# Value reads of an attention stage, from SyncE's DMA queue to GpSimd's

## The chip, the cores and the metric

One Trainium2 chip, of which the kernel uses one core. The metric is the device time of one execution in microseconds, as the median of several runs; lower is better. The kernel before takes 4233.45 us (three runs, 4229.98 to 4238.81).

## The reference, cut to what matters

The program is a transformer block with two kinds of attention and a mixture of experts, followed by two layers of a second kind with three kinds of attention each. The change touches only the place where attention reads its inputs from HBM, so this is the part to keep in mind (all float32):

```python
def mla_attention(q, k, v):          # first block, 8 heads, 1024 keys
    s = jnp.einsum('bqhd,bkhd->bhqk', q_blk, k).astype(jnp.float32) * scale
    p = jax.nn.softmax(s, axis=-1).astype(v.dtype)
    return jnp.einsum('bhqk,bkhd->bqhd', p, v)

out_a = mla_attention(q, k, v)                         # first block
out_b = dilated_attention(dq, dk, dv)                  # first block, 8 heads
for l in range(2):                                     # second block, 1280 keys
    oa = diff_attend(qa, ka_all, va_all, lam)          # 4 heads, 2 maps each
    yb = gqa_attend(qb, kb_all, vb_all)                # 6 heads
    yn = neighbourhood_attend(qn, kn, vn, kn_c, vn_c, rpb, rows)   # 6 heads
```

Scores are products of queries q with keys k; a softmax follows; the result is the product of the probabilities with the values v. A value row of one head is 64 floats, 256 bytes, and heads lie side by side in HBM, so one head's values are 1024 (or 1280) separate pieces of 256 bytes.

## The kernel before, in words

The program is a chain of stages with a barrier of all engines between them. Three of the stages are attention, all built by `stage_attention`: `am` (in the trace from 477 to about 930 us), and `aa0` and `aa1` (from 2275 and from 3517 us). In the trace the two `aa` stages share the name `aa`.

Inside a stage the work is cut into **units**, a unit being a pair of heads: 8 of them in `am` (4 with the operands `q_mla`, `k_mla`, `v_mla`, then 4 dilated ones), 10 in each `aa` (4 pairs of maps, 3 grouped, 3 near). A unit is 8 or 10 tiles of 128 queries. For each tile TensorE makes the scores (L1101), VectorE their maximum (L1180 or a custom instruction), ScalarE the exponentials (L1230), TensorE transposes them (L1112), ScalarE and VectorE copy the transposes out (L1218, L1188), and TensorE multiplies them with the values (L1131). Another transpose and a scaling by VectorE (L1168) end a tile, and SyncE stores it (L1072) from one of six buffers.

The inputs of a unit lie in one half of a tensor `op` with two halves: unit u uses half u % 2. There are two kinds of inputs. **Operands** are the queries and keys, split in a high and a low part (generator `operands`); their pieces are rows of 4 or 5 KB in HBM. **Values** come from `value_operands`: two DMAs per unit, one for each head, of 1024 (`am`) or 1280 (`aa`) pieces of 256 bytes, 256 or 320 KB. The operands count on the semaphore pair `ld`, the values on `lv`. TensorE waits for `ld` before the first scores of a unit, and for `lv` only before the unit's first product with values, after several scores.

All of these reads are issued by SyncE (function `loads`, L1058 operands and L1060 values), with one exception: of the first unit's operands every second one, the keys, is issued by ScalarE (L1237). `loads(0)` and `loads(1)` go out as soon as the stage begins. For u of 2 and more, `loads(u)` goes out when unit u - 2 is finished, on `pv`, the count of tiles whose product with the values is done; `unit_end[u]` is the count at which unit u ends. SyncE's list is otherwise the store of each tile in turn, each behind a wait for VectorE (`od`). So on SyncE's queue the order at a stage's start is: operands of unit 0, values of unit 0, operands of unit 1, values of unit 1, then the stores.

GpSimd does one thing in these stages: when the output weights have landed (`w_in`) and the last but one unit is over, it splits them in 8 steps (L1253, L1255) for the stage that follows, in the half of `op` that has come free. It issues no DMA in an attention stage. It does elsewhere: the projection results at L574, the residual stream at L1505, and the gathers and scatters of the experts at L1642 and L1650.

Of the kernel before, what the change touches and what calls it, by code (L numbers as in the profile page):

```python
# [135 lines left out]
def _build(nc, a, k, out, ctx):  # L136
# [5 lines left out]
    def sem(name):  # L142
        sems.append(nc.alloc_semaphore(name))
        return sems[-1]
# [808 lines left out]
    def stage_attention(name, groups, slots_, weight, asides=(), prepare=None):  # L953
# [7 lines left out]
        units = [(g_, p) for g_ in groups for p in range(g_.pairs)]  # L961

        unit_of = [units.index((g_, p)) for g_, p, _, _ in steps]
        unit_end = [sum(g_.nq for g_, _ in units[:u + 1]) for u in range(len(units))]
        loaded = [sum(16 * g_.n_loads for g_, _ in units[u % 2:u + 1:2]) for u in range(len(units))]

        nth = [sum(s[0].SB == g_.SB for s in steps[:h]) for h, (g_, _, _, _) in enumerate(steps)]
        base = [nth[h] % steps[h][0].SB * steps[h][0].banks * 512 for h in range(n)]
        ends = [base[h] + steps[h][0].banks * 512 for h in range(n)]
# [8 lines left out]
        def tiles_at(s, behind):  # L978
# [3 lines left out]
        ld, lv = ([sem(f"{name}_{s}{b}") for b in range(2)] for s in ("ld", "lv"))  # L982
        ex0, tr0 = sem(f"{name}_ex0"), sem(f"{name}_tr0")
        sc, mx, ex, tr, eva, evd, pv, oc, ft, od = (
            sem(f"{name}_{s}") for s in ("sc", "mx", "ex", "tr", "eva", "evd", "pv", "oc", "ft", "od"))
# [6 lines left out]
        with ExitStack() as st_:  # L992
# [22 lines left out]
            def values_of(g_, b):  # L1015
                return op[:, b, g_.v_at:g_.cols].rearrange("p (t d) -> p t d", d=2 * dv)

            def operands(u):


                g_, p = units[u]
                b = u % 2
                q_, k_, _, _ = g_.addr(p)
                for j in range(2):
                    if g_.wide:
                        for x in (HIGH, LOW):
                            yield qT(g_, b, x, j, slice(0, g_.dq)), q_[x][:, j, :]
                            yield kT(g_, b, x, j, slice(0, g_.dq)), k_[x][j]
                        continue
                    parts = ((HIGH, HIGH), (LOW, HIGH), (HIGH, LOW), (LOW, LOW))[0:P // g_.dq]  # L1030
                    for m, (qx, kx) in enumerate(parts):
                        rows = slice(m * g_.dq, (m + 1) * g_.dq)
                        yield qT(g_, b, 0, j, rows), q_[qx][:, j, :]
                        yield kT(g_, b, 0, j, rows), k_[kx][j]
                        if g_.dq == 64:
                            yield kL(g_, b, j, rows), k_[LOW][j]

            def value_operands(u):
                g_, p = units[u]
                for j, vj in enumerate(g_.addr(p)[2]):  # L1040
                    yield values_of(g_, u % 2)[:, :, j * dv:(j + 1) * dv], vj.rearrange("(t p) d -> p t d", p=P)
# [11 lines left out]
            @block.sync  # L1053
            def _(sp):
                def loads(u):

                    for dst, src in itertools.islice(operands(u), 0, None, 1 if u else 2):
                        sp.dma_start(dst, src).then_inc(ld[u % 2], 16)  # L1058
                    for dst, src in value_operands(u):
                        sp.dma_start(dst, src).then_inc(lv[u % 2], 16)  # L1060

                n_aside = 0
                loads(0)
                loads(1)
                for m in range(M):
                    for u in range(2, len(units)):
                        if unit_end[u - 2] == m + 1:
                            sp.wait_ge(pv, m + 1)
                            loads(u)
                    g_, p, t, _ = steps[2 * m]  # L1070
                    sp.wait_ge(od, m + 1)
                    sp.dma_start(g_.addr(p)[3][t * P:(t + 1) * P, :], o[:, m % OR]).then_inc(st[m % OR], 16)  # L1072
                    if m == 0 and prepare is not None:
                        prepare[0](sp, extra_ready)
                    if m == 2:
                        sp.dma_start(w_sb[:, :, :], w_src.rearrange("(k p) n -> p k n", p=P)).then_inc(w_in, 16)
                        for aside in asides:
                            n_aside += aside(sp, aside_done)
                if n_aside:
                    sp.wait_ge(aside_done, 16 * n_aside)  # L1080
                for b in range(OR):
                    if len(range(b, M, OR)):
                        sp.wait_ge(st[b], 16 * len(range(b, M, OR)))
# [163 lines left out]

            @block.gpsimd
            def _(pool):
                pool.wait_ge(w_in, 16)  # L1250
                pool.wait_ge(pv, unit_end[-2])
                for c in range(KC):
                    pool.tensor_copy(wH[:, c, :].bitcast(F32R), w_sb[:, c, :]).then_inc(w_split, 1)  # L1253
                    pool.wait_ge(w_split, 2 * c + 1)
                    pool.tensor_tensor(w_part[:, c, :].bitcast(F32R), w_sb[:, c, :], wH[:, c, :], ALU.subtract)\  # L1255
                        .then_inc(w_split, 1)
                pool.wait_ge(w_split, 2 * KC)
# [1143 lines left out]
```

## Time and profile before

| what | value |
|---|---|
| median of the runs | 4233.45 us (4229.98 to 4238.81) |
| the profiled execution, its own time | 4241.43 us |
| its span, first to last instruction | 4239.6 us |
| TensorE busy | 3618.3 us, 85% of the span |
| VectorE, ScalarE, GpSimd busy | 59%, 48%, 18% |
| mean granted TensorE clock | 0.926 of full |
| SyncE's queue (q1) | 413216 packets, 576.55 MB, 43.8% of 16 engines |
| GpSimd's queue (q0) | 8096 packets, 30.02 MB, 2.4% |
| ScalarE's queue (q10) | 3812 packets, 13.69 MB, 1.0% |

Busy shares are means over stages with different limits, so they don't tell what a DMA's place is worth. For that one reads the waits by engine, then the stretch of the trace where a wait ends, then the DMA queues in that stretch. A DMA queue's "share of 16 engines" can pass 100%, since packets overlap on an engine.

### The profile page before, as it was taken

The page shows a single profiled execution, that of the slowest core. Times are in us where ns is not written, and L with a number is a line of the kernel's source. Part 1 is how long each engine was busy: PE and PEld are TensorE (multiplying, and loading weights), DVE is VectorE, ACT ScalarE, POOL GpSimd, SP SyncE. Part 2 cuts the span into 40 slices and gives each one's busy share as a digit, 9 for nine tenths or more (in the row PEclk, how much of TensorE's full clock was granted, in tenths as well). Part 3 has the DMA queues.
Part 4 walks back from the last instruction along what each step waited for, and adds up shares of the span by engine and source line. Part 5 has one row for each costly group of instructions (what it writes and reads, how often), then busy time and mean ns, then how long its engine had stood idle before and what let it go on. Part 6 is the DMA issues. An engine that isn't in the chain of part 4 may idle for free. (4 is left out here: it accounts for less than half of the span.)

```text
span 4239.6 us, 68993 instructions
## 1 busy us (share of the span) xinstructions
PE 3618.3 (85%) x24823; PEld 2980.6 (70%) x24823; DVE 2504.6 (59%) x4458; ACT 2043.9 (48%) x3629; POOL 782.3 (18%) x464
## 2 busy tenths in 40 slices
PE   3996699988659999759997899965979997899759
PEld 3993488776548888648886677854768786788647
DVE  1204366433577888557653777755647745877655
ACT  1315455751047777552223666654442225666542
POOL 0212200020026665413340000002013430000020
PEclk7998799999679999879998999997989998999989
DMA  7126643412869999643234434341233326244413
GB/s 278 58 72 225 195 119 68 87 42 74 342 255 388 396 396 396 228 162 102 88 103 115 137 78 88 65 98 54 79 131 113 109 85 190 56 92 92 85 56 96
DMA packets 425466, 624.68 MB, mean 147 GB/s; under 512 B 118693, under 2 KB 281157, under 8 KB 424101
## 3 DMA queue, kind: packets, MB, share of 16 engines
q1 hardware_dynamic: 413216, 576.55, 43.8%
q0 software_dynamic: 8096, 30.02, 2.4%
q10 hardware_dynamic: 3812, 13.69, 1.0%
q8 instruction: 198, 3.24, 0.3%
q14 instruction: 144, 1.17, 0.1%
HBM read 486.20 MB, written 133.97 MB: 146 GB/s over the span
## 5 line engine op out<-in xcount | busy, mean ns | idle before, releaser
L1230 ACT ACTIVATE aa_prob<-aa_ps,aa_nm 128x256 f32<-128x256 f32 (+2 forms) x680 | 473.5, 696 | 287.0 <-DVEq L1181 248.9
L1101 PE MATMUL aa_ps<-aa_op 128*128 128x512 f32 (+2 forms) x1408 | 376.0, 380 | 177.9 <-DVEq L1189 130.4
L1180 DVE TENSOR_REDUCE aa_nm<-aa_ps 128x1 f32<-128x1280 f32 (+1 forms) x252 | 345.9, 1373 | 227.4 <-PE aa_ps L1101 214.6
L1101 PEld LDWEIGHTS aa_ps<-aa_op 128*128 128x128 f32 x1408 | 235.8, 193 | 298.7 <-issue 158.6
L1989 PE MATMUL pr_ps<-pr_wH,hT_part 128*128 128x512 f32 (+1 forms) x1120 | 429.5, 383 | 0.0
L1721 ACT ACTIVATE ex_high<-ex_ring 128x2048 fp32r<-128x2048 f32 x192 | 368.7, 1920 | 98.3 <-PE ex_pg L1697 43.2
L1767 DVE TENSOR_TENSOR ex_ring_part<-ex_ring,ex_high 128x2048 fp32r<-128x2048 f32 x144 | 377.1, 2619 | 52.4 <-ACTq L1722 40.6
L1131 PE MATMUL aa_po<-aa_pT,aa_op 128*64 128x128 f32 x5552 | 388.7, 282 | 0.0
L1989 PE MATMUL pr_ps<-pr_wH,x_sb_part 128*128 128x512 f32 x896 | 361.1, 403 | 24.4 <-DVEq L2065 20.5
L1112 PE MATMUL aa_ps<-ident,aa_prob 128*128 128x128 f32 x2776 | 376.4, 279 | 6.1 <-ACTq L1234 5.9
L1989 PE MATMUL pr_ps<-pr_ws_part,x_sb_part 128*128 128x512 f32 x896 | 354.0, 395 | 0.0
L1131 PEld LDWEIGHTS aa_po<-aa_pT,aa_op 128*64 128x64 f32 x5552 | 300.5, 138 | 59.0 <-issue 44.2
L1112 PEld LDWEIGHTS aa_ps<-ident,aa_prob 128*128 128x128 f32 x2776 | 324.9, 144 | 15.9 <-ACTq L1234 9.4
L1188 DVE COPY aa_pT<-aa_ps 128x768 f32<-128x768 f32 (+1 forms) x320 | 255.1, 797 | 46.6 <-PE aa_ps L1112 9.1
L1662 POOL TENSOR_TENSOR ex_ring_part<-ex_ring,ex_high 128x2048 fp32r<-128x2048 f32 x48 | 242.9, 5059 | 215.1 <-ACTq L1722 215.1
L1218 ACT ACTIVATE aa_pT<-aa_ps 128x512 f32<-128x512 f32 (+2 forms) x360 | 193.7, 538 | 141.5 <-PE aa_ps L1112 128.9
L1989 PEld LDWEIGHTS pr_ps<-pr_wH,hT_part 128*128 128x128 f32 x1120 | 211.8, 189 | 44.9
L1253 POOL CAST aa_op<-w_out 128x1024 fp32r<-128x1024 f32 x16 | 16.6, 1037 | 1180.2 <-PE aa_po L1131 1180.2
L2125 POOL TENSOR_TENSOR pr_ws_part<-pr_ws,pr_wH 128x512 fp32r<-128x512 f32 x96 | 129.7, 1355 | 475.4 <-ACTq L2017 471.2
L1101 PE MATMUL am_ps<-am_op 96*128 96x512 f32 (+1 forms) x640 | 184.7, 419 | 36.1 <-DMA am_op<-k_mla 30.0
L1989 PEld LDWEIGHTS pr_ps<-pr_wH,x_sb_part 128*128 128x128 f32 x896 | 169.9, 190 | 61.0 <-DVEq L2060 21.2
L1989 PEld LDWEIGHTS pr_ps<-pr_ws_part,x_sb_part 128*128 128x128 f32 x896 | 170.2, 190 | 33.9
(298 smaller groups left out, 6984.9 us busy)
## 6 DMA issues: line engine op xcount, KB each, us to landing
ex_ring<-in_w_gate SPq DMA_DIRECT2D x64, 1024.0 KB, 9.9
ex_ring<-in_w_up SPq DMA_DIRECT2D x64, 1024.0 KB, 8.3
ex_ring<-in_w_down SPq DMA_DIRECT2D x64, 1024.0 KB, 8.0
aa_op<-z_d SPq DMA_DIRECT2D x120, 320.0 KB, 9.5
z_d<-pr_zT SPq DMA_DIRECT2D x120, 256.0 KB, 2.8
pr_ws<-in_w_in SPq DMA_DIRECT2D x14, 2048.0 KB, 8.7
mod_w<-in_w_ada SPq DMA_DIRECT2D x10, 2048.0 KB, 13.4
rt_mw<-in_w_ada SPq DMA_DIRECT2D x8, 2048.0 KB, 16.5
```

The source lines that it names most:

```text
L1101: mm = tensor.matmul(ps[:, base[h] + at:base[h] + at + m], q.bitcast(F32R), kk.bitcast(F32R), start=i == 0, stop=i == len(ab) - 1)
L1112: mm = tensor.transpose(ps[:, cols], prob[:, cols], ident[:, :])
L1131: mm = tensor.matmul(po[j * dv:(j + 1) * dv, 0:P], v[:, key, j * dv:(j + 1) * dv], pT[:, m % 2, j, at:at + P], start=c == 0, stop=c == len ...
L1180: vector.tensor_reduce(most, scores[:, 0:g_.count[t]], AX.X, ALU.max, negate=True)
L1188: vector.tensor_copy(pT[:, g // 2 % 2, j, c0:c1], ps[:, base[g] + c0:base[g] + c1])
L1218: scalar.activation(pT[:, g // 2 % 2, j, c0:c1], ps[:, base[g] + c0:base[g] + c1], ACT.Copy)
L1230: scalar.activation(prob[:, base[h] + c0:base[h] + c1], ps[:, base[h] + c0:base[h] + c1], ACT.Exp, bias=nm[:, h % 4:h % 4 + 1], scale=-1.0 ...
L1662: pool.tensor_tensor(w_part[:, c % SL].bitcast(F32R), w_sb[:, c % SL], wH[:, c % HL], ALU.subtract)\
L1721: scalar.activation(wH[:, c % HL].bitcast(F32R), w_sb[:, c % SL], ACT.Copy)
L1767: vector.tensor_tensor(w_part[:, c % SL].bitcast(F32R), w_sb[:, c % SL], wH[:, c % HL], ALU.subtract)
L1989: mm = tensor.matmul(ps[:, g % 4, c0:c1], x.bitcast(F32R), w[:, i % WS, kk, c0:c1].bitcast(F32R), start=kk == 0 and m == 0, stop=kk == KC ...
L2125: pool.tensor_tensor(w_part[w].bitcast(F32R), w_sb[w], wH[w], ALU.subtract).then_inc(w_low, 1)
```

## The change

The two values DMAs of each unit leave SyncE's `loads` and are issued by GpSimd, at the head of its list, with their own wait for the unit that used the same half of `op`. The semaphores, destinations and sources are the same. GpSimd's split of the output weights now stands behind the last unit's values. There are 28 units in the three stages, so 56 DMAs move: 16 in `am` and 20 in each `aa`.

```diff
                     for dst, src in itertools.islice(operands(u), 0, None, 1 if u else 2):
                         sp.dma_start(dst, src).then_inc(ld[u % 2], 16)
-                    for dst, src in value_operands(u):
-                        sp.dma_start(dst, src).then_inc(lv[u % 2], 16)
...
             @block.gpsimd
             def _(pool):
+                for u in range(len(units)):
+                    if u >= 2:
+                        pool.wait_ge(pv, unit_end[u - 2])
+                    for dst, src in value_operands(u):
+                        pool.dma_start(dst, src).then_inc(lv[u % 2], 16)
                 pool.wait_ge(w_in, 16)
                 pool.wait_ge(pv, unit_end[-2])
```

## Rows read from the trace of the kernel before

**Rows 1.** The waits between engines, whole span: waited for: us in total, times, longest.

```profile
PE aa_ps L1101 <- DMA aa_op<-z_d: 34.3, 2, 18.4
PE am_ps L1101 <- DMA am_op<-k_mla: 30.0, 1, 30.0
```

**Rows 2.** Timeline, the starts of the three stages: start us, us, instruction.

```profile
477.02 1.96 SPq L1058 DMA_DIRECT2D am_op<-q_mla  x4
...
490.96 7.06 PE L1101 MATMUL am_ps<-am_op 96*128 96x512 f32 x18 [30.00 <-DMA am_op<-k_mla]
...
505.40 1.09 PE L1131 MATMUL am_po<-am_pT,am_op 128*64 128x128 f32 x16
...
2274.67 3.77 SPq L1058 DMA_DIRECT2D aa_op<-z_d  x8
...
2289.95 2.50 PE L1101 MATMUL aa_ps<-aa_op 128*128 128x512 f32 x6 [18.40 <-DMA aa_op<-z_d]
...
3516.82 1.81 SPq L1058 DMA_DIRECT2D aa_op<-z_d  x4
...
3528.33 2.50 PE L1101 MATMUL aa_ps<-aa_op 128*128 128x512 f32 x6 [15.88 <-DMA aa_op<-z_d]
```

**Rows 3.** Windows at the starts; the last two columns are DMA share and GB/s.

```profile
477.00:481.50 4.50, 0.00 (x0) 0.00 (x0) 0.00 (x0) 1.28 (x1) 0.00 (x0) 0.50 0.81 198
481.50:491.00 9.50, 0.04 (x1) 0.04 (x1) 0.00 (x0) 0.00 (x0) 0.00 (x0) 0.50 1.06 264
2274.70:2279.20 4.50, 0.00 (x0) 0.00 (x0) 0.00 (x0) 0.82 (x1) 0.00 (x0) 0.54 0.83 176
2279.20:2290.00 10.80, 0.04 (x1) 0.05 (x1) 0.00 (x0) 0.47 (x1) 0.00 (x0) 0.50 1.08 208
3516.80:3521.30 4.50, 0.00 (x0) 0.00 (x0) 0.00 (x0) 1.28 (x1) 0.00 (x0) 0.58 1.06 232
3521.30:3528.30 7.00, 0.00 (x0) 0.00 (x0) 0.00 (x0) 0.00 (x0) 0.00 (x0) 0.50 1.08 204
```

**Rows 4.** SyncE's queue (packets, MB, share), 477 to 491, 2274.7 to 2290, 3516.8 to 3528.3.

```profile
q1 hardware_dynamic: 1450, 1.83, 57.0%
...
q1 hardware_dynamic: 2000, 1.72, 60.2%
...
q1 hardware_dynamic: 1332, 1.20, 55.7%
```

**Rows 5.** SyncE's and ScalarE's queues from 489 to 491 us.

```profile
q1 hardware_dynamic: 1024, 0.28, 85.1%
q10 hardware_dynamic: 58, 0.17, 31.1%
```

**Rows 6.** GpSimd's DMA at 252.65 us, then its queue, 257 to 258 and 258 to 259.

```profile
252.65 0.90 POOL L574 DMA_DIRECT2D proj<-p_os  x1 [1.89 <-DVEq L562]
...
q0 software_dynamic: 27, 0.12, 28.9%
...
q0 software_dynamic: 89, 0.39, 95.1%
```

**Rows 7.** GpSimd's 16 DMAs at 1052.21 us, then both queues from 1058 to 1062.

```profile
1052.21 8.44 POOL L1505 DMA_DIRECT2D x_d<-x_sb  x16 [140.99 <-DVEq L1443]
...
q0 software_dynamic: 294, 0.95, 58.4%
q1 hardware_dynamic: 300, 0.61, 39.4%
```

**Rows 8.** GpSimd's gather at 1202.59 us, then its queue from 1204 to 1205.

```profile
1202.59 1.03 POOL L1642 DMA_INDIRECT ex_xe<-h_d,idx_c  x1 [141.93 <-POOLq L1540]
...
q0 software_dynamic: 22, 0.09, 58.6%
```

**Rows 9.** Timeline of SyncE's queue: the values of one unit, the operands of the next.

```profile
2507.50 8.66 SPq L1060 DMA_DIRECT2D aa_op<-proj  x2
2564.34 7.65 SPq L1058 DMA_DIRECT2D aa_op<-z_d  x12
```

## The prediction

> **What bounds the kernel now.** I read the waits of TensorE first, since it is busy for 85% of the span, and asked where it waits for the data that this change touches. In the whole trace it waits in an attention stage for a DMA only three times: once in `am` and twice in `aa` [rows 1], and no wait names the values. Then I looked at where these three are, in the timeline [rows 2]: all stand at the very start of a stage. From the first issue to the first scores it takes 490.96 - 477.02 = 13.9 us, 15.3 us and 11.5 us, in which no compute engine has work. So the starts are bound by the arrival of unit 0's operands; behind them each stage is bound by its chain of scores, exponentials and products, and the transfers of units 2 and up are hidden: from the issue of one unit's values to the next unit's reads pass 57 us (2564.34 - 2507.50), with 7.65 us for operands a unit of about 64 us, and all of its reads are issued in the first 16 us or so (7.65 and 8.66) [rows 9]. Third, the windows over the three starts [rows 3]: after 4.5 us the 16 DMA engines are fully busy (share 1.06 to 1.08) and move 264, 208 and 204 GB/s. Whatever is put in front of unit 0's operands there costs its bytes divided by this rate.
>
> **The change part by part.** A change of 0.2%, 8.5 us, is about what a measurement of this kernel can tell from none.
>
> *Issue on SyncE, removed.* Of 56 DMAs, two take 8.66 us of its queue at a unit's change [rows 9]; at a start they stand behind unit 0's operands. What is queued behind them are unit 1's operands, not needed for a whole unit, and the stores, of which six can be open while a tile takes some 6.4 us (64 us by 10 tiles). So I cost this at nothing, in either direction: it is hidden behind some 38 us of tiles in flight, and if that cover were gone, the stores held up by 16 us of issues would show as VectorE's wait at L1168.
>
> *Issue on GpSimd, added.* The one row that resembles a values DMA is L574, of 1024 pieces of 1472 bytes: 0.90 us of GpSimd [rows 6]. 56 such are 50 us, on an engine that has nothing else to do there until its split of the weights. That split waits for the end of the last but one unit; the last values go out one unit earlier, so it isn't held up. Nothing. The new wait for `pv` is the one that SyncE had, and behind it on GpSimd stand only values and the split.
>
> *Arrival of the values, moved.* At a unit's change two units' distance gives some 40 us of cover, against 4 to 5 us more before GpSimd's packets come (below). At a start the first product with values in `am` is at 505.40 [rows 2], 28 us after the issue; unit 0's values, 0.52 MB, even at a third of 264 GB/s take 6 us. Nothing.
>
> *The starts, where the cost is.* Before, both units' values are behind the operands in SyncE's own queue, and only the tail of ScalarE's keys shares the engines with them. How much that is: SyncE moved 1.83, 1.72 and 1.20 MB until the first scores [rows 4], of which the queries are 4 x 384 KB = 1.57, 8 x 160 KB = 1.31 and 8 x 128 KB = 1.05 MB. So 0.26, 0.41 and 0.15 MB of values were in front. After the change GpSimd has the values of units 0 and 1 to issue at once: 1.05 MB in `am`, 1.31 MB in each `aa`, on a queue of their own beside the two with operands.
>
> When do they come? L574's DMA is issued at 252.65 and its queue shows its first packets after 257 [rows 6]: 4.5 us. I take that. By then the operands have moved 4.5 us x 198, 176 and 232 GB/s = 0.89, 0.79 and 1.04 MB [rows 3] of 3.15, 2.62 and 2.36 MB (8 x 384 KB; 16 x 160 KB; 8 x 160 and 8 x 128 KB). There remain 2.26, 1.83 and 1.32 MB.
>
> How do they share? With both queues full, GpSimd's moved 294 packets and SyncE's 300 [rows 7], one to one, and GpSimd's are filled: 0.39 MB in 89 is 4.4 KB each, three pieces of 1472 bytes [rows 6]. SyncE's small pieces were not held to one a turn either: 1024 of them went beside 58 large ones, 0.28 MB beside 0.17 [rows 5]. So a queue of small pieces takes its full share of bytes, here one of three: GpSimd moves half of what the operands still move. That is 1.13, 0.92 and 0.66 MB, the first capped at the 1.05 that there is. Less what was in front before: 0.79, 0.51 and 0.51 MB more. At 264, 208 and 204 GB/s: 3.0 + 2.4 + 2.5 = **7.9 us**.
>
> The bounds: if the values find room that operands can't use (these write 32 to 96 partitions each, values all 128), nothing is added and what stood in front leaves: 0.26, 0.41 and 0.15 MB at the same rates, 1.0 + 2.0 + 0.7 = 3.7 us less than now. If all of both units' values go in front, 0.79, 0.90 and 1.16 MB are added: 3.0 + 4.3 + 5.7 = 13.0 us. I keep the share of one in three, since its two halves (4.5 us, one to one) have a row each.
>
> Here the Trainium skill speaks against the change. Its page DMA: Bandwidth & Descriptors, section Issuing engines are not separate DMA queues, says that DMAs from ScalarE, SyncE and GpSimd run on the same 16 engines and interleave, so another issuer saves only issue time; the one-to-one packets of the rows agree. The same page, section Specifications, gives about 1 us to GpSimd's first byte, against 4.5 us in the row; by it the sum would be near that of the second rival below. The row decides.
>
> The sum is +7.9 us, on the profiled execution 4241.4 + 7.9 = 4249.3 us. That execution was 8 us above the median; I put the difference on the median: 4233.45 + 7.9 = **4241.4 us**, just inside of 0.2%.
>
> **The rivals.**
>
> *Hidden (22%).* GpSimd's packets come late or fit in beside the others. For it: at a full share the starts move only 204 to 264 GB/s [rows 3], while 0.39 MB in 1 us, 390 GB/s, went through GpSimd's queue alone at 258 us [rows 6], so something other than the engines' number holds the operands back. Against: 1058 to 1062, where the second queue took its half [rows 7]. Then 4233.45 - 3.7 = 4229.8 us, up to no change.
>
> *At once (17%), the slower side.* The gather at 1202.59, on quiet queues, has its first packets before 1205 [rows 8], 2 us after issue. Place: the three starts. With 2 us the operands have moved 0.40, 0.35 and 0.46 MB, GpSimd moves 1.05, 1.14 and 0.95 MB, and the extra is 0.79, 0.73 and 0.80 MB: 3.0 + 3.5 + 3.9 = 10.4 us, 4243.9 us. The last two starts gain or lose 0.5 us each per microsecond of delay, so it passes 8.5 us and counts as slower where the first packets come sooner than 3.9 us. With a larger share than a third it ends at +13.0, 4246.5 us.
>
> *SyncE set free (6%).* If stores or reads behind the 8.66 us do hold someone, each of some 25 changes could give back a fraction of it: 0.5 us each is 12 us, 4221 us. Against: six open stores, and no wait of that kind in the trace.
>
> *GpSimd's issue holds VectorE (5%).* 56 issues of 0.90 us are 50 us if VectorE stands still for each; with half on the path +25, 4258 us. The Trainium skill (SBUF — State Buffer) has such a lock between the two, for VectorE's instructions with two inputs in SBUF or in a fast mode. Against: in these stages VectorE mostly reads PSUM, and units are long.
>
> That the change doesn't do what it says I leave out: the issuer of a DMA is fixed in the program.
>
> **How the numbers follow.** The forecast, 50%, has +4 to +11.5 us around 7.9, as the delay may be a microsecond off and the share too: 0.28 of it within 0.2%, 0.22 above. Hidden: 0.20 same, 0.02 faster. At once: 0.17 slower. Set free: 0.06 faster. Held: 0.05 slower. That makes faster 0.08, same 0.48, slower 0.44. The range takes hidden as its lower end and the full front plus a few us of run-to-run spread as its upper: 4228 to 4250 us.
>
> **What would show it.** The wait for the operands at the three starts: 17, 18 and 14 us from issue to first scores if I am right, 13, 13 and 11 if hidden, 17, 19 and 15 if at once. GpSimd's queue in the first 15 us: first packets 4.5 us in, 1.0, 0.9 and 0.7 MB before the first scores. SyncE's queue free 8 us earlier at a change, with nothing following from it; GpSimd busy 50 us more. I am wrong if these waits stay as they are and the time moves, or if a wait for values shows at L1131.

## The result, and the profile after

| | before | after |
|---|---|---|
| median of the runs | 4236.90 us (6 runs, 4229.98 to 4239.40) | 4254.27 us (6 runs, 4250.66 to 4260.22) |
| profiled execution, span | 4239.6 us | 4253.3 us |
| VectorE busy | 2504.6 us | 2507.1 us |
| GpSimd busy | 782.3 us | 835.6 us |
| GpSimd's queue (q0) | 8096 packets, 30.02 MB | 13216 packets, 47.32 MB |

The change costs 17 us: the ratio is 1.0042, 95% interval 1.0032 to 1.0053. The forecast had 7.9 us on a median of 4233.45 us; three more runs have put the median of before at 4236.90. The measured loss is over twice the forecast one, and the measured time is 4.3 us above the range's end at 4250. Some 3.5 us of this are the shift of the median of before; had the range stood on 4236.90, its end would be 4253.5, still below what was measured.

The waits of TensorE in the changed kernel, the view of [rows 1] (waited for: us in total, times, longest):

```profile
PE aa_ps L1099 <- DMA aa_op<-z_d: 46.7, 2, 24.4
PE am_ps L1099 <- DMA am_op<-k_mla: 36.0, 1, 36.0
```

Against 34.3 and 30.0 before, they have grown by 12.4 and 6.0 us, 18.4 us together. That is as much as the whole loss; what is left to find is why it isn't 7.9. (The spans of these two executions differ by 13.7 us only. From the end of `am` to the start of `aa0`, which the change doesn't touch, the one before took 1337.2 us and the one after 1331.7; the ten other traces have 1330.1 to 1340.9 there.) The timeline of the changed kernel at the three starts, the view of [rows 2] (start us, us, instruction):

```profile
476.34 2.50 SPq L1058 DMA_DIRECT2D am_op<-q_mla  x5
476.34 2.26 ACTq L1235 DMA_DIRECT2D am_op<-k_mla  x4
476.78 3.55 POOL L1252 DMA_DIRECT2D am_op<-v_mla  x4 [8.82 <-POOLq L150]
...
496.27 7.61 PE L1099 MATMUL am_ps<-am_op 96*128 96x512 f32 x18 [36.00 <-DMA am_op<-k_mla]
...
2274.72 11.19 SPq L1058 DMA_DIRECT2D aa_op<-z_d  x24
2275.20 3.95 POOL L1252 DMA_DIRECT2D aa_op<-proj  x4 [17.04 <-POOLq L1921]
2295.95 2.50 PE L1099 MATMUL aa_ps<-aa_op 128*128 128x512 f32 x6 [24.36 <-DMA aa_op<-z_d]
...
3521.41 11.41 SPq L1058 DMA_DIRECT2D aa_op<-z_d  x24
...
3541.13 2.50 PE L1099 MATMUL aa_ps<-aa_op 128*128 128x512 f32 x6 [22.34 <-DMA aa_op<-z_d]
```

From first issue to first scores: 19.9, 21.2 and 19.7 us. SyncE's `x24` is the place to look at: unit 0's 8 queries and unit 1's 16 operands now go out in one row, with no values between them.

Here the third start of the kernel before has to be corrected. Its row at 3516.82 in [rows 2] came from a window that began in the middle of the issues and cut four of eight off. The whole row is this:

```profile
3515.06 3.58 SPq L1058 DMA_DIRECT2D aa_op<-z_d  x8
```

So the third start took 13.3 us before, not 11.5, and the three waits were 13.9, 15.3 and 13.3, 42.5 us in all, against 60.9 after.

Next the DMA queues (packets, MB, share of 16 engines) from the first issue until ScalarE's last packet of unit 0's keys, which is what TensorE waits for (the windows end up to 0.25 us behind it). Of the kernel before, 477.02 to 490.21, 2274.67 to 2288.95, 3515.06 to 3527.58:

```profile
q1 hardware_dynamic: 842, 1.67, 52.5%
q10 hardware_dynamic: 448, 1.57, 43.4%
...
q1 hardware_dynamic: 1089, 1.49, 54.3%
q10 hardware_dynamic: 384, 1.31, 42.6%
...
q10 hardware_dynamic: 384, 1.31, 48.2%
q1 hardware_dynamic: 807, 1.16, 48.1%
```

Of the changed kernel, 476.34 to 495.52, 2274.72 to 2294.45, 3521.41 to 3540.13:

```profile
q10 hardware_dynamic: 448, 1.57, 37.3%
q1 hardware_dynamic: 504, 1.80, 36.4%
q0 software_dynamic: 299, 1.03, 22.4%
...
q1 hardware_dynamic: 412, 1.44, 39.0%
q10 hardware_dynamic: 384, 1.31, 34.4%
q0 software_dynamic: 315, 1.09, 25.0%
...
q10 hardware_dynamic: 384, 1.31, 39.2%
q1 hardware_dynamic: 415, 1.17, 32.3%
q0 software_dynamic: 313, 1.09, 26.2%
```

Added up, the keys' last packet came after 3.24, 2.80 and 2.47 MB before and after 4.40, 3.84 and 3.57 MB now, at mean rates of 246, 196 and 197 GB/s before and 229, 195 and 191 now. The extra 1.16, 1.04 and 1.10 MB at the rates of before are 4.7 + 5.3 + 5.6 = 15.6 us of the 18.4. Some 2.0 us more come from the lower rates of now, and 0.8 from the time between the last key's packet and the first scores, which grew from 0.8, 1.2 and 0.9 us to 0.9, 1.6 and 1.2.

What SyncE's queue moved beyond its queries (1.57, 1.31, 1.05 MB) was 0.10, 0.18 and 0.11 MB before, all values, and is 0.23, 0.13 and 0.12 MB now, all operands of unit 1. The place that the values left did not stay empty.

That nothing is lost later shows in two ways. From the first scores to the first instruction of the next stage (`o_tp`, L1302 before and L1305 after, in the timeline at 937.46, 2953.09 and 4120.72 before and at 942.98, 2958.72 and 4134.60 after) the stages last 446.5, 663.1 and 592.4 us before, 446.7, 662.8 and 593.5 after. And 630 us of `aa0`, from 20 us behind its first scores, in the windows view of the kernel before and of the changed one (us, then PE, PEld, DVE, ACT, POOL busy, granted clock, DMA share, GB/s):

```profile
2309.95:2939.95 630.00, 547.19 (x5025) 439.34 (x5024) 441.80 (x897) 400.85 (x1001) 26.79 (x16) 0.97 0.36 83
```

```profile
2315.95:2945.95 630.00, 547.82 (x5027) 440.23 (x5025) 442.48 (x897) 401.64 (x1001) 41.96 (x32) 0.97 0.35 83
```

VectorE does as many instructions in as many microseconds, with GpSimd 15 us busier beside it.

### The profile page after: what moved, and what is told of

Read it like the earlier page. It is cut to its first block and busy times, and to the rows that moved or that the text cites. A ratio compares the mean times of both kernels' runs of the same rounds, so it can differ in the third digit from the quotient of the medians.

```text
span 4253.3 us, 68993 instructions
## 1 busy us (share of the span) xinstructions
PE 3612.7 (85%) x24823; PEld 2976.1 (70%) x24823; DVE 2507.1 (59%) x4458; ACT 2046.5 (48%) x3629; POOL 835.6 (20%) x520
## 3 DMA queue, kind: packets, MB, share of 16 engines
q0 software_dynamic: 13216, 47.32, 4.5%
q8 instruction: 198, 3.24, 0.3%
## 5 line engine op out<-in xcount | busy, mean ns | idle before, releaser
L1129 PE MATMUL aa_po<-aa_pT,aa_op 128*64 128x128 f32 x5552 | 388.9, 282 | 0.0
L1129 PEld LDWEIGHTS aa_po<-aa_pT,aa_op 128*64 128x64 f32 x5552 | 300.8, 138 | 58.9 <-issue 43.4
L1252 POOL DMA_DIRECT2D aa_op<-proj x40 | 38.1, 958 | 1051.9 <-PE aa_po L1129 1023.8
L1992 PEld LDWEIGHTS pr_ps<-pr_wH,x_sb_part 128*128 128x128 f32 x896 | 169.9, 190 | 60.9 <-DVEq L2063 20.9
```

What stands on the lines that cost most here:

```text
L1129: mm = tensor.matmul(po[j * dv:(j + 1) * dv, 0:P], v[:, key, j * dv:(j + 1) * dv], pT[:, m % 2, j, at:at + P], start=c == 0, stop=c == len ...
L1992: mm = tensor.matmul(ps[:, g % 4, c0:c1], x.bitcast(F32R), w[:, i % WS, kk, c0:c1].bitcast(F32R), start=kk == 0 and m == 0, stop=kk == KC ...
```

## The experiments

Ten kernels ran. Theory A: all is lost at the three starts. Rival B: GpSimd's issues or its queue cost something of their own. Line numbers in the fences are each kernel's own. The table has what all are compared by: from first issue to first scores at each start, in us, out of the timelines, and the time against the kernel before on the same chip.

| kernel | starts | sum | ratio to before (95%) |
|---|---|---|---|
| before | 13.9, 15.3, 13.3 | 42.5 | 1 |
| after | 19.9, 21.2, 19.7 | 60.9 | 1.0042 (1.0032 to 1.0053) |
| 1 late only | 15.2, 14.9, 13.4 | 43.4 | 0.9996 (0.9987 to 1.0005) |
| 2 first only | 19.0, 21.2, 20.5 | 60.7 | 1.0040 (1.0027 to 1.0053) |
| 3 unit 1 held | 18.7, 21.0, 19.1 | 58.8 | 1.0031 (1.0019 to 1.0043) |
| 4 GpSimd behind | 14.3, 14.9, 13.6 | 42.8 | 1.0004 (0.9996 to 1.0013) |
| 5 SyncE behind | 13.9, 14.7, 13.2 | 41.8 | 1.0002 (0.9993 to 1.0012) |
| 6 both behind | 14.1, 14.5, 13.2 | 41.8 | 1.0008 (0.9999 to 1.0017) |
| 7 one unit | 17.3, 18.5, 17.8 | 53.6 | 1.0038 (1.0024 to 1.0051) |
| 8 first head | 8.8, 8.7, 8.2 | 25.6 | 0.9970 (0.9958 to 0.9982) |
| 9 values first, SyncE | 20.1, 20.6, 19.6 | 60.3 | 1.0036 (1.0023 to 1.0050) |
| 10 as 7 | 17.2, 20.0, 17.8 | 54.9 | 1.0012 (1.0003 to 1.0021) |

**1, late only** (`e1_late_only`). The values of units 0 and 1 back on SyncE's queue, with a semaphore pair `lw` of their own:

```diff
+                    for dst, src in value_operands(u) if u < 2 else ():
+                        sp.dma_start(dst, src).then_inc(lw[u % 2], 16)
...
-                for u in range(len(units)):
+                for u in range(2, len(units)):
```

> Values of units 0 and 1 are back on SyncE's queue behind the operands, with a semaphore pair of their own; GpSimd reads the values of units 2 and up. Theory A (the loss is made at the three stage starts, where unit 0's keys get a third of the engines in place of half): waits from first issue to first scores back at 13.9, 15.3 and 11.5 us, time as before within 3 us. Rival B (GpSimd's issues or its packets beside running units cost time, for example by holding VectorE): 50 of the 56 DMAs still are on GpSimd, so most of the 17 us stay, 12 us or more above before.

**2, first only** (`e2_first_only`). The other half: GpSimd reads for units 0 and 1, SyncE for the rest.

```diff
+                    for dst, src in value_operands(u) if u >= 2 else ():
+                        sp.dma_start(dst, src).then_inc(lw[u % 2], 16)
...
-                for u in range(len(units)):
+                for u in range(2):
```

> Only the values of units 0 and 1 are read by GpSimd, those of later units by SyncE. Theory A: the whole loss of the change, 15 to 20 us above before, and waits of 20, 21 and 20 us at the starts. Rival B: 12 of 56 DMAs on GpSimd leave a fifth of the loss, 3 to 4 us above before.

The first measured 4235.62 us against 4236.97 (1.4 us less, interval 5.5 less to 2.1 more), the second 4254.54 against 4236.97. The 12 DMAs of units 0 and 1 cost all of it, the other 44 nothing that the runs can tell. (The 50 DMAs in the first expectation are a miscount of 44, and its 11.5 us at the third start, like the 12 and 14 us further down, rests on the misread row.) The place is settled for A; B falls.

**3, unit 1 held** (`e3_hold_unit1`). The changed kernel, but unit 1's operands wait for unit 0's.

```diff
                 loads(0)
+                sp.wait_ge(ld[0], loaded[0])
                 loads(1)
```

> The changed kernel, but SyncE waits for unit 0's operands before it issues unit 1's, so that at a start only unit 0's operands and GpSimd's values share the engines. Theory A1 (half of the loss comes from unit 1's operands, which move up in SyncE's queue to where the values stood and compete with ScalarE's keys): 7.9 us above before, as the sum on record had it, and waits of some 17, 18 and 14 us. Rival A2 (GpSimd's small pieces take more than their bytes, unit 1's operands play no part): waits and time stay as in the changed kernel, 17 us above before.

It measured 13.7 us above before (4250.65 against 4236.97), and the starts are shorter than the changed kernel's by 2.1 us only. A1 as I had put it, half of the loss, falls: unit 1's operands cost 2.1 us. Their bytes give 2.2 us (0.23/246, 0.13/196 and 0.12/197 MB by GB/s), though this size is good to a microsecond at best, as the fourth and sixth kernels will show. A2 is right that GpSimd's values are the bulk, and most of it is their bytes: the 0.95, 1.01 and 1.01 MB more than before until the last key are 14.1 us of the 16.3 by which the starts are longer than before. The third kernel's queues until the last key, 472.40 to 490.56, 2270.16 to 2289.87, 3520.68 to 3538.57:

```profile
q10 hardware_dynamic: 448, 1.57, 38.0%
q1 hardware_dynamic: 448, 1.57, 33.2%
q0 software_dynamic: 316, 1.05, 24.6%
...
q1 hardware_dynamic: 384, 1.31, 36.3%
q10 hardware_dynamic: 384, 1.31, 34.3%
q0 software_dynamic: 338, 1.19, 27.8%
...
q10 hardware_dynamic: 384, 1.31, 38.0%
q0 software_dynamic: 322, 1.12, 30.1%
q1 hardware_dynamic: 384, 1.05, 29.9%
```

This was the very case that my sum described, with 7.9 us. GpSimd moved 1.05, 1.19 and 1.12 MB in it, where the sum had 1.05, 0.92 and 0.66, and what left the front was 0.10, 0.18 and 0.11 MB, where the sum subtracted 0.26, 0.41 and 0.15.

**4, GpSimd behind** (`e4_pool_behind`). GpSimd waits for unit 0's operands before any value.

```diff
             def _(pool):
+                pool.wait_ge(ld[0], loaded[0])
                 for u in range(len(units)):
```

> The changed kernel, but GpSimd waits for unit 0's operands before it issues any values, so at a start unit 0's and unit 1's operands are alone. Theory A: the tail of the keys shares the engines with one queue only, as before; waits at the starts 14, 15 and 12 us, time within 3 us of before, while all 56 DMAs are GpSimd's. Rival B: 12 us or more above before.

As A has it: the starts are back, and so is the time (4240.06 against 4236.97, within the noise), with all 56 DMAs on GpSimd.

**5, SyncE behind** (`e5_sp_behind`), an edit of the kernel before, and **6, both behind** (`e6_both_behind`), the edits of 3 and 4 together:

```diff
+                    if u == 0:
+                        sp.wait_ge(ld[0], loaded[0])
                     for dst, src in value_operands(u):
                         sp.dma_start(dst, src).then_inc(lv[u % 2], 16)
```

> The kernel before, but SyncE waits for unit 0's operands before it issues unit 0's values and all of unit 1, so at a start nothing at all is beside unit 0's operands. Theory A: until the last packet of the keys 0.10, 0.18 and 0.11 MB of other data go beside them in the kernel before; without it the waits shrink by 0.4, 0.9 and 0.6 us, 1.9 us in all, which is less than the runs resolve: same time as before, waits of 13.5, 14.4 and 12.7 us. Rival (what stands behind in SyncE's queue is what holds the starts): waits shorter by 3 us each or more.

> The changed kernel with both waits: GpSimd's values and SyncE's unit 1 wait for unit 0's operands. All 56 values DMAs are GpSimd's. Theory A: as the previous one, within 3 us of before, waits of 13.5, 14.4 and 12.7 us. Rival (a cost of GpSimd's queue that is not at the starts): above before by more than 8 us.

Both times are those of before within their intervals. The starts sum to 41.8 us: with nothing at all beside the operands, 0.7 us are won, not 1.9, since the rate was a little lower as well (238, 189 and 192 GB/s in the fifth kernel). So behind the operands either queue is equally good.

Kernels 4 and 6 differ at the starts in unit 1's operands alone. Until the last key 0.33, 0.17 and 0.21 MB of them went beside unit 0's in the fourth. By bytes over the rates of before that is 3.3 us, but its starts are only about 1 us longer, at 254, 204 and 202 GB/s against 235, 193 and 190. What stands behind the operands in their own queue costs less than its bytes.

**7, one unit** (`e7_one_unit`): half of the dose.

```diff
                 for u in range(len(units)):
+                    if u == 1:
+                        pool.wait_ge(ld[0], loaded[0])
```

> The changed kernel, but GpSimd issues only unit 0's values at once and waits for unit 0's operands before those of unit 1: half of the bytes beside the operands, 0.52, 0.66 and 0.66 MB. Theory A (the cost is bytes in front over the rate of 246, 196 and 197 GB/s): 2.1 + 3.3 + 3.3 = 8.8 us above before, waits of 16, 18.6 and 16.6 us. Rival (the cost is the third queue being there, whatever its bytes, or GpSimd's late start): most of the loss stays, 14 us or more.

**10, the same once more** (`e10_one_unit_again`).

> The kernel with one unit's values beside the operands once more, since its time (16 us above before, of 5 runs) and its waits (11.1 us longer) did not fit each other well. If the waits are all of it: 9 to 13 us above before. If there is a cost besides: 16 us again.

The waits are 53.6 and 54.9 us, 11.1 and 12.4 above before, where GpSimd's bytes alone gave 8.8. Here too unit 1's operands moved up, 0.70 and 0.89 MB of them until the last key; with all bytes counted as for the changed kernel, the two come to 10.2 and 11.2 us.

Their times disagree: 4254.09 us (5 runs) against 4235.11, 19.0 above, and 4242.58 (11 runs) against 4238.09, 4.5 above, on two chips, with intervals that don't meet. Both miss what was expected of them. In the other kernels (the eighth aside, whose first scores need only half of the operands) the differences from before in time and in waits agree within 4.3 us; in these two they are 8 us apart, once to each side. The waits rise with the bytes beside the operands, 42.5, 53.6 and 60.9 us for none, one and two units; the times of this kernel by themselves prove nothing finer. Such scatter goes with the granted TensorE clock. Of the seventh kernel's five executions the two with a mean of 0.930 and 0.928 took 4244.41 and 4248.37 us, the three with 0.924 to 0.926 took 4254.09 to 4256.78; the eleven of the tenth had 0.927 to 0.930. In the same 630 us of `aa0` it was 0.97 before and after, 0.96 in the second, third and ninth kernels and 0.95 in the sixth, with no link to where values are read. The seventh kernel's trace is of its fastest execution, 9.3 us above before, which fits its waits; the slower ones left no trace, so why the two sets differ stays open.

**9, values first on SyncE** (`e9_values_first`): the same values in front, and GpSimd issues nothing.

```diff
+                    for dst, src in value_operands(u) if u >= 2 else ():
+                        sp.dma_start(dst, src).then_inc(lv[u % 2], 16)
...
+                for u in range(2):
                     for dst, src in value_operands(u):
                         sp.dma_start(dst, src).then_inc(lv[u % 2], 16)
...
                 loads(0)
                 loads(1)
```

> The kernel before, but SyncE issues the values of units 0 and 1 ahead of unit 0's operands; no DMA of an attention stage is GpSimd's. Theory A (the cost is what lies in front of or beside unit 0's operands, whoever issues it): 1.05, 1.31 and 1.31 MB in front, the same total as in the third kernel, so waits of about 18.7, 21 and 19 us and 13 to 18 us above before. Rival (GpSimd's queue has a cost of its own, the late start of its packets or their gathering into 4 KB): the same bytes on SyncE's queue cost clearly less, under 8 us.

Its waits of TensorE:

```profile
PE aa_ps L1104 <- DMA aa_op<-z_d: 45.9, 2, 23.7
PE am_ps L1104 <- DMA am_op<-q_mla: 36.1, 1, 36.1
```

4252.55 us against 4238.09, 60.3 us at the starts: nearly the changed kernel. What releases `am` is now `q_mla`, SyncE's queries, since the values are in their way and not in the keys'. Until the first scores all queues together moved 4.54, 4.33 and 4.02 MB here and 4.60, 4.15 and 3.77 MB in the changed kernel, against 3.39, 3.03 and 2.62 before. So the loss needs neither GpSimd as the issuer, nor its late first packet, nor its gathering of small pieces; what it needs is bytes ahead of unit 0's operands or beside them. One difference remains: SyncE issues the values for 5.3 us in `am` (5.7 in `aa0`) before the first queries. The 16 engines had values and keys to move meanwhile, but what this delay by itself costs no kernel shows.

**8, first head** (`e8_first_head`). If arrival binds the starts, work can begin with a part. On top of kernel 5, the operands of unit 0's first head count on a semaphore `lf`, half of them, and only the second head waits for the rest:

```diff
-                    if t == 0 and j == 0:
+                    if u == 0 and t == 0 and j == 0:
+                        pe.wait_ge(lf, 16 * half)
+                    if t == 0 and j == (1 if u == 0 else 0):
                         pe.wait_ge(ld[u % 2], loaded[u])
```

> The fifth kernel, and unit 0's operands count on two semaphores, one for each head, so that the first head's scores start when its half has landed. If the starts are bound by the arrival of operands, as all theories have it: first scores 6 us after the first issue in place of 13 to 15, the second head's scores when all has landed, and the first head's scores, maximum and exponentials hidden: 2.5 to 4 us less for each start, 8 to 12 us below before (4226 to 4230). If something else also holds the starts (the clock, a table load), no gain beyond the fifth kernel's.

The timeline of its second start:

```profile
2264.99 3.77 SPq L1060 DMA_DIRECT2D aa_op<-z_d  x8
2273.68 1.43 PE L1108 MATMUL aa_ps<-aa_op 128*128 128x512 f32 x3 [11.84 <-DMA aa_op<-z_d]
2275.14 1.49 DVE L1187 TENSOR_REDUCE aa_nm<-aa_ps 128x1 f32<-128x1280 f32 x1 [42.46 <-PE aa_ps L1108]
2276.70 1.12 ACT L1237 ACTIVATE aa_prob<-aa_ps,aa_nm 128x1024 f32<-128x1024 f32 x1 [6.74 <-DVEq L1188]
...
2279.55 1.43 PE L1108 MATMUL aa_ps<-aa_op 128*128 128x512 f32 x3 [4.44 <-DMA aa_op<-z_d]
```

The first head's scores, maximum and exponentials all lie ahead of the second head's scores at 14.6 us. It measured 4224.32 us against 4235.11, 0.30% less than before (0.18% to 0.42%), so it beats both kernels. From first issue to the next stage its three stages take 459.0, 673.0 and 600.8 us, before 460.4, 678.4 and 605.7: 11.8 us less. The sum is as expected, the stages are not: 2.5 to 4 us were expected of each, and `am` gave 1.4, the other two 5.4 and 4.9. First scores came after 8.8, 8.7 and 8.2 us, not 6. Half of the bytes at the mean rates until then (228, 196 and 188 GB/s) are 6.9, 6.7 and 6.3 us, and the time from the last packet to the first scores, 0.8 to 1.2 us in the kernel before, comes on top. The rest is that 64 to 65% of unit 0's bytes had moved by the first scores (2.00 of 3.15, 1.70 of 2.62, 1.54 of 2.36 MB), so some of the second head's went beside the first's.

## Why the prediction was wrong, point by point

**What bounds the kernel: right.** The three starts were the only place, and units 2 and up cost nothing that shows (kernels 1 and 2). One number there was misread, the third start's first issue, from a clipped window.

**Issue on SyncE, issue on GpSimd, arrival of the values, each at nothing: right.** GpSimd is busy 53 us more (50 expected) with nobody waiting, no wait for values shows at L1129 (L1131 before), and a SyncE queue 8 us freer at a change gives back nothing.

**The starts: the main mechanism right, one part of it missing, two terms mis-sized and the rate too high.**

- The step "Less what was in front before" failed, 3.7 us of the sum. It counted SyncE's bytes until the first scores (0.26, 0.41, 0.15 MB), though the keys' last packet comes 0.8 to 1.2 us earlier (0.10, 0.18, 0.11). That is 1.9 of the 3.7. The rest is the part of the mechanism that was missing: the queue was not left with a gap when the values were taken from it, as unit 1's operands moved up and put 0.23, 0.13 and 0.12 MB there. In all there was nothing to subtract.
- The step "GpSimd moves half of what the operands still move" was short in the `aa` stages: 0.92 and 0.66 MB against 1.09 and 1.09, which at 196 and 197 GB/s is 0.9 and 2.2 us. One packet to one packet was right: from GpSimd's first packet to the last key, its queue, SyncE's and ScalarE's moved 299, 309 and 288 packets (482.50 to 495.40), 314, 290 and 285 (2279.10 to 2294.40), and 305, 274 and 277 (3525.88 to 3539.92). But in bytes that is 36% and 39% for GpSimd in the `aa` stages, not a third, and unit 1's operands are a part of what it shared with. The clipped window made up 0.12 MB of the third start's 0.43: in the first 4.5 us the operands moved 0.81 MB (179 GB/s), not 1.04. The same window had SyncE's queue at 1.20 MB where 1.30 is right, so 0.25 and not 0.15 would have been subtracted, and in the sum its two errors nearly cancel.
- These two give 7.9 + 3.7 + 3.1 = 14.7 us. Of the other 3.7 of the 18.4, 0.9 is for the most part that I divided by the rates of the fullest stretch, 264, 208 and 204 GB/s, while the means over a whole start are 246, 196 and 197. Another 2.0 is that with three queues they are 229, 195 and 191, and 0.8 is the longer time from the last key's packet to the first scores. The sum had neither of these.
- The delay of GpSimd's packets, 4.5 us, came out as 6.2 in `am` and 4.4 and 4.5 in the `aa` stages, from the first issue of the stage; GpSimd's own issue is 0.4 to 0.5 us behind that. What sets it stays open. The row that I took it from had SyncE's queue at 96% of 16 engines beside it (253 to 257 us), but the gather with its 2 us wasn't on quiet queues either: SyncE's moved 356 GB/s from 1203 to 1204. The Trainium skill (DMA: Bandwidth & Descriptors, section Specifications) has about 1 us to the first byte; the measurement decides. The same page of the Trainium skill, section Issuing engines are not separate DMA queues, says that DMAs of all issuers interleave on the same engines; kernels 2 and 9 agree, with 60.7 and 60.3 us for the same values from either issuer.

**The rivals.** Hidden fell: the values found no room beside the operands, and the total rate fell rather than rose. At once had the right size of bytes for the wrong reason: its upper end, both units' values in front, is 13.0 us and was the nearest. SyncE set free and GpSimd holding VectorE both fell with kernels 1 and 4. The range ended at 4250.0 since I took that upper end with the same subtraction in it; without it, it would have been 16.7 us.

## What to carry to other kernels

At a cold start the order in the queues is the schedule. What moves ahead of the first needed operands, or beside them from another queue, is paid for in about its bytes over the start's rate; what stands behind them in their own queue costs little (kernels 4 to 6: a microsecond or less over three starts). Moving a DMA to another queue does two things, it puts the DMA beside what it stood behind, and it lets what stood behind it move up; count both, up to the last packet that the waiting engine needs. If later reads must come from another queue, hold them behind a semaphore of the first: that took the whole loss away here, though it won nothing over the kernel before. Letting the first compute wait for its own part only did win, 0.3%.

## What the runs showed of the hardware

- GpSimd's queue needs longer before it moves: first packets 4.1 to 6.5 us after the stage's first issue in the changed kernel and in kernels 2, 3, 7 and 10, against 1.0 us for SyncE's and 1.4 to 1.9 for ScalarE's. Two queue views of the changed kernel, 476 to 482 and 482 to 483 us:

```profile
q1 hardware_dynamic: 176, 0.66, 41.9%
q10 hardware_dynamic: 143, 0.52, 31.0%
...
q10 hardware_dynamic: 32, 0.13, 49.7%
q1 hardware_dynamic: 28, 0.11, 40.6%
q0 software_dynamic: 8, 0.03, 12.6%
```

- GpSimd's queue gathers small pieces: 17.3 MB of values in 5120 packets. Of these 896 are packets of 4 bytes, 16 for each of the 56 DMAs, and the other 4224 have 4096 bytes, 16 pieces each. On SyncE's queue each 256-byte piece was a packet (its count fell by 68480, which is 67584 pieces and the same 896). It brought no time: kernels 2 and 9 take the same.
- The rate at a start, 190 to 250 GB/s, did not rise with a third queue or with values that write all 128 partitions.
- Two parts of the same load don't land one after the other: in kernel 8, when the first head's scores came, 64 to 65% of all operands' bytes had moved, though they wait for half.
